# Gate and up packets as 16 matmuls, high weights against both input parts in 512 columns

## The edit

In a gate or up packet, the high weights are multiplied with the high and the low input part in one matmul of 512 columns, whose result takes a whole PSUM bank; the low weights are multiplied with the high input part into the first half of the bank. VectorE scales both halves of the gate bank, sums the halves into the gate tile, sums the halves of the up bank into the gate's bank, and goes on from there. The first feature tile of each block keeps the old form. Two semaphores are added (`gate_scaled`, `up_summed`).

```diff
--- before.py
+++ after.py
@@ -639,6 +639,8 @@
 
     gate_ps, up_ps = [k.ps[:, 4 + b, 0:SEQ] for b in range(2)], [k.ps[:, 6 + b, 0:SEQ] for b in range(2)]
     y = k.ps[:, 0:4, :]
+    both = lambda bank: k.ps[:, bank, :].rearrange("p (a t) -> p a t", a=2)
+    halves = lambda bank: k.ps[:, bank, :].rearrange("p (a t) -> p t a", a=2)
     base = FT * q
     if k.x_mode == "fed":
         k.copies += 2
@@ -681,27 +683,52 @@
         sum_squares(k, dve, r)
         norm_rstd(k, dve, r)
 
-        def one(b, f, n_gate, n_up, first=False):
+        def parts(b, f, h):
+
+            hh, hl = k.h[:, b, 0, :], k.h[:, b, 1, :]
+            dve.wait_ge(k.h_made, f)
+            dve.tensor_copy(hh, h).then_inc(k.h_high, 1)
+            dve.wait_ge(k.h_high, f)
+            dve.tensor_tensor(hl, h, hh.bitcast(F32), ALU.subtract).then_inc(k.h_ready, 1)
+
+        def first(f, n_gate, n_up):
 
             dve.wait_ge(k.tile_done, n_gate)
-
-            if not first:
+            dve.tensor_tensor(k.gate_t[:, 0, :], gate_ps[0], k.rstd[:, 0:SEQ], ALU.mult).then_inc(k.gate_ready, 1)
+            dve.engine_nop().then_inc(k.gate_scaled, 1)
+            dve.wait_ge(k.tile_done, n_up)
+            h = up_ps[0]
+            dve.tensor_tensor(h, h, k.rstd[:, 0:SEQ], ALU.mult).then_inc(k.up_made, 1)
+            dve.wait_ge(k.up_made, f)
+            dve.wait_ge(k.silu_ready, f)
+            dve.tensor_tensor(h, h, k.gate_s[:, 0, :], ALU.mult).then_inc(k.h_made, 1)
+            dve.engine_nop().then_inc(k.up_summed, 1)
+            parts(0, f, h)
+
+        def one(b, f, n_gate, n_up, second=False):
+
+            rstd = bcast(k.rstd[:, 0:SEQ], 2)
+            dve.wait_ge(k.tile_done, n_gate)
+
+            if not second:
                 dve.wait_ge(k.silu_ready, f - 2)
-            dve.tensor_tensor(k.gate_t[:, b, :], gate_ps[b], k.rstd[:, 0:SEQ], ALU.mult).then_inc(k.gate_ready, 1)
+            dve.tensor_tensor(both(4 + b), both(4 + b), rstd, ALU.mult).then_inc(k.gate_scaled, 1)
+            dve.wait_ge(k.gate_scaled, f)
+            dve.tensor_reduce(k.gate_t[:, b, :], halves(4 + b), AX_X, ALU.add).then_inc(k.gate_ready, 1)
             dve.wait_ge(k.tile_done, n_up)
 
-            h, hh, hl = up_ps[b], k.h[:, b, 0, :], k.h[:, b, 1, :]
+            h = gate_ps[b]
+            dve.wait_ge(k.gate_ready, f)
+            dve.tensor_reduce(h, halves(6 + b), AX_X, ALU.add).then_inc(k.up_summed, 1)
+            dve.wait_ge(k.up_summed, f)
             dve.tensor_tensor(h, h, k.rstd[:, 0:SEQ], ALU.mult).then_inc(k.up_made, 1)
             dve.wait_ge(k.up_made, f)
             dve.wait_ge(k.silu_ready, f)
             dve.tensor_tensor(h, h, k.gate_s[:, b, :], ALU.mult).then_inc(k.h_made, 1)
-            dve.wait_ge(k.h_made, f)
-            dve.tensor_copy(hh, h).then_inc(k.h_high, 1)
-            dve.wait_ge(k.h_high, f)
-            dve.tensor_tensor(hl, h, hh.bitcast(F32), ALU.subtract).then_inc(k.h_ready, 1)
-
-        one(0, base + 1, packet + 1, packet + 2, first=True)
-        one(1, base + 2, packet + 3, packet + 4, first=True)
+            parts(b, f, h)
+
+        first(base + 1, packet + 1, packet + 2)
+        one(1, base + 2, packet + 3, packet + 4, second=True)
         with dve.Fori(0, (FT - 2) // 4) as i:
             for j in range(4):
                 n = packet + 5 + 3 * j
@@ -724,9 +751,16 @@
 
             pe.wait_ge(k.lo_done, wait)
             hi, lo = (p.rearrange("p (c m) -> p c m", c=DC) for p in parts_of(k, n))
+            bank = (4, 6)[w] + b
             for c in range(DC):
-                last = matmul3(pe, (gate_ps, up_ps)[w][b], hi[:, c, :], lo[:, c, :],
-                               k.xs[:, 0, c, 0:SEQ], k.xs[:, 1, c, 0:SEQ], c == 0, c == DC - 1)
+                if c:
+                    pe.matmul(k.ps[:, bank, 0:SEQ], lo[:, c, :], k.xs[:, 0, c, 0:SEQ], start=False, stop=False,
+                              skip_group_check=True)
+                last = pe.matmul(both(bank), hi[:, c, :], k.xs[:, :, c, 0:SEQ], start=(c == 0), stop=(c == DC - 1),
+                                 skip_group_check=True)
+                if c == 0:
+                    pe.matmul(k.ps[:, bank, 0:SEQ], lo[:, c, :], k.xs[:, 0, c, 0:SEQ], start=False, stop=False,
+                              skip_group_check=True)
             last.then_inc(k.tile_done, 1)
 
         def down(b, n, wait, f, stop=False):
```

More of the change, by code:

```diff
@@ L2588, in name_semaphores @@
      k.ml_den, k.ml_exp, k.ml_hz, k.ml_ss, k.ml_s, k.ml_sq, k.ml_rms, k.ml_vcopied, k.ml_vt,
-     k.ml_vtc, k.ml_cc, k.ml_num, k.ml_sT, k.ml_inv, k.ml_tap, k.ml_kc, k.ml_gv, k.ml_o, k.mix_sum, k.mix_high, k.xs_free, k.x_copied, k.y_done, k.meta_scaled, k.meta_high, k.w_if_in, k.w_gate_made, k.meta_summed, k.sq_sum, k.gla_normed, k.gla_high) = (
+     k.ml_vtc, k.ml_cc, k.ml_num, k.ml_sT, k.ml_inv, k.ml_tap, k.ml_kc, k.ml_gv, k.ml_o, k.mix_sum, k.mix_high, k.xs_free, k.x_copied, k.y_done, k.meta_scaled, k.meta_high, k.w_if_in, k.w_gate_made, k.meta_summed, k.gate_scaled, k.up_summed, k.sq_sum, k.gla_normed, k.gla_high) = (
         sem(n) for n in """ml_conv ml_bd ml_xc ml_qkv ml_gate ml_act ml_gf ml_dve ml_mb ml_den ml_exp ml_hz
-        ml_ss ml_s ml_sq ml_rms ml_vcopied ml_vt ml_vtc ml_cc ml_num ml_sT ml_inv ml_tap ml_kc ml_gv ml_o mix_sum mix_high xs_free x_copied y_done meta_scaled meta_high w_if_in w_gate_made meta_summed sq_sum gla_normed gla_high""".split())
+        ml_ss ml_s ml_sq ml_rms ml_vcopied ml_vt ml_vtc ml_cc ml_num ml_sT ml_inv ml_tap ml_kc ml_gv ml_o mix_sum mix_high xs_free x_copied y_done meta_scaled meta_high w_if_in w_gate_made meta_summed gate_scaled up_summed sq_sum gla_normed gla_high""".split())
     (k.pr_s, k.pr_sc, k.pr_rcol, k.pr_t, k.pr_ht, k.pr_g, k.pr_e, k.pr_gate, k.pr_sqdone, k.px_bank) = (
```

## The program it belongs to

```python
SEQ, D_MODEL, D_FF, DEPTH = 256, 1024, 2816, 2

def swiglu(h, w_gate, w_up, w_down):
    return (jax.nn.silu(h @ w_gate) * (h @ w_up)) @ w_down

for i in range(DEPTH):
    x = x + 0.5 * swiglu(rmsnorm(x, ffn1_norm[i]), ffn1_w_gate[i], ffn1_w_up[i], ffn1_w_down[i])
    ...  # a mixer
    x = x + 0.5 * swiglu(rmsnorm(x, ffn2_norm[i]), ffn2_w_gate[i], ffn2_w_up[i], ffn2_w_down[i])
```

## Where the time went without the edit

| what | value |
| --- | --- |
| median of 3 runs | 2016.28 us (2016.1 to 2017.99) |
| the profiled execution: time, span | 2013.3 us, 2011.6 us |
| granted TensorE clock, mean | 0.992 of full speed |
| busy share of the span: TensorE, its weight loads | 92%, 72% |
| busy share: VectorE, ScalarE, GpSimd | 53%, 47%, 63% |
| share of the chain that ended last: TensorE, DMA, VectorE | 68%, 15%, 7% |

### One profiled run, no edit

The page is one execution under the profiler, slowest core; times in us unless marked ns, Lnnn a source line. Parts: engine busy times, 40 slices in busy tenths (PEclk is TensorE's granted clock), DMA queues, the critical chain, the costliest instruction groups (busy, mean ns, idle before and its releaser), DMA issues.

```text
span 2011.6 us, 32357 instructions
## 1 busy us (share of the span) xinstructions
PE 1845.1 (92%) x11438; PEld 1455.3 (72%) x11438; DVE 1061.6 (53%) x2368; ACT 953.0 (47%) x1785; POOL 1267.9 (63%) x724
## 2 busy tenths in 40 slices
PE   8999999999999999999999998988997877777787
PEld 7999889999999997899998877884452323222222
DVE  3222553222422287632247874658866777677664
ACT  5344655444543455654457343464544444444443
POOL 7888656888788875288878942476743443344432
PEclk9999999999999999999999998999999999999999
DMA  7566544666566654266654431469999999999997
GB/s 245 183 183 186 150 146 139 187 186 181 177 186 181 185 162 133 61 179 186 184 171 136 132 111 42 121 201 416 421 420 422 421 421 422 421 421 422 420 411 301
DMA packets 98270, 486.41 MB, mean 242 GB/s; under 512 B 11888, under 2 KB 12912, under 8 KB 65152
## 3 DMA queue, kind: packets, MB, share of 16 engines
q1 hardware_dynamic: 60304, 213.20, 35.6%
q0 software_dynamic: 36864, 268.45, 32.2%
q10 hardware_dynamic: 1008, 3.54, 0.5%
HBM read 484.10 MB, written 1.05 MB: 241 GB/s over the span
## 4 chain that ended last, share of the span: by engine, by line
PE 68%; DMA 15%; DVE 7%; ACT 6%; issue 3%; POOL 1%; DVEq 0%; ACTq 0%; POOLq 0%
PE ps L168 18%; PE ps L170 17%; PE ps L169 17%; DMA arena<-uv_tab,arena 15%; PE ps L2364 9%; DVE arena L2523 2%; ACT arena L2279 1%; PE ps L1651 1%; POOL arena L2414 1%; PE ps L1640 1%; ACT L2271 1%; ACT L2264 1%; ACT split L202 0%; ACT arena L2275 0%; PE ps L1642 0%
## 5 line engine op out<-in xcount | busy, mean ns | idle before, releaser
L512 POOL TENSOR_TENSOR split<-raw,split 128x1024 fp32r<-128x1024 f32 x365 | 873.8, 2399 | 350.7 <-ACT split L202 342.1
L202 ACT ACTIVATE split<-raw 128x1024 fp32r<-128x1024 f32 x398 | 420.5, 1059 | 598.2 <-PE ps L170 598.2
L168 PE MATMUL ps<-xs,split 128*128 128x256 f32 (+1 forms) x2272 | 650.3, 286 | 8.5 <-DVE xs L209 4.6
L169 PE MATMUL ps<-xs,split 128*128 128x256 f32 (+1 forms) x2272 | 641.1, 282 | 0.0
L170 PE MATMUL ps<-xs,split 128*128 128x256 f32 (+1 forms) x2272 | 640.8, 282 | 0.0
L2364 PE MATMUL ps<-arena 128*128 128x512 f32 x1024 | 497.7, 617 | 119.1 <-ACT arena L2279 118.8
L2414 POOL DMA_INDIRECT arena<-uv_tab,arena x256 | 275.8, 1077 | 341.9 <-PE ps L2364 321.0
L2364 PEld LDWEIGHTS ps<-arena 128*128 128x128 f32 x1024 | 179.1, 191 | 426.4 <-ACT arena L2279 281.8
L168 PEld LDWEIGHTS ps<-xs,split 128*128 128x128 f32 x2272 | 431.1, 190 | 25.6 <-issue 14.9
L170 PEld LDWEIGHTS ps<-xs,split 128*128 128x128 f32 x2272 | 431.7, 190 | 0.0
L169 PEld LDWEIGHTS ps<-xs,split 128*128 128x128 f32 x2272 | 429.3, 189 | 2.5 <-issue 2.2
(11 more groups left out here) (374 smaller groups left out, 1958.1 us busy)
## 6 DMA issues: line engine op xcount, KB each, us to landing
raw<-wstream SPq DMA_DIRECT2D x402, 512.0 KB, 3.6
arena<-uv_tab,arena POOLq DMA_INDIRECT x256, 15.2
arena<-small SPq DMA_DIRECT2D x1, 1195.0 KB
arena<-xT SPq DMA_DIRECT2D x1, 1024.0 KB, 5.6
arena<-keys ACTq DMA_DIRECT2D x1, 1024.0 KB, 6.6
arena<-rows ACTq DMA_DIRECT2D x1, 512.0 KB, 4.4
raw<-rows ACTq DMA_DIRECT2D x1, 512.0 KB, 8.2
out<-raw ACTq DMA_DIRECT2D x1, 512.0 KB, 7.8
```

The lines of the kernel that those rows point to most:

```text
L168: pe.matmul(out, w_hi, x_hi, start=start, stop=False, **kw)
L169: pe.matmul(out, w_hi, x_lo, start=False, stop=False, **kw)
L202: act.activation(parts_of(k, m)[0], raw_slot(k, m), ACT.Copy).then_inc(k.hi_done, 1)
L512: pool.tensor_tensor(lo, raw_slot(k, n), hi.bitcast(F32), ALU.subtract).then_inc(k.lo_done, 1)
```

## Timing with the edit

About level: a run takes 0.46% less time than it did.

The changed kernel takes 2006.13 us (median of 5 runs, 2002.98 to 2012.44), the kernel before 2016.18 us (5 runs, 2014.81 to 2017.99). The ratio is 0.9954 with a 95% interval of 0.9937 to 0.9971: faster by 0.5%. The forecast was 2009 us.

What follows compares the result with a forecast made beforehand. TensorE was taken to bound the kernel in the feed-forward blocks, its matmuls starting without a break. The terms summed as 2016.3 - 7.5 + 0.3, about 2009 us, with a range of 2004 to 2016.

Steps and rivals of the forecast that it cites:

- The columns stay, only the cost per matmul goes: Feed-forward gate and up packets: columns stay 24 times 256; one 512-column matmul takes 0.2322 us against 0.2378 for two.
- 0.045 us a packet: TensorE, feed-forward blocks: 0.0056 us saved per joined pair, eight times in each of 168 packets.
- The forecast of 7.5 us: TensorE's saving over 168 new-form packets, 42 in each of four blocks, all on the path setting the end.
- VectorE's three added passes of 0.70 us cost nothing: Feed-forward tiles: three 512-column passes replace one of 256, 1.7 us more in an 8.5 us period busy for about 2.1.
- Its chain after the up packet: VectorE, up packet to split tile: grows to about 2.7 us, must fit under a 2.86 us down packet at block end.
- the give-back: At the end of a block, VectorE's longer chain gives back less than 1 us; the sum adds 0.3 us.
- GpSimd not held up by VectorE's wide passes: Feed-forward splits: GpSimd keeps 0.4 us idle per packet; splits of 2.40 us beside today's passes speak against a hold-up.
- the strongest rival: VectorE's 512-column passes stretch GpSimd splits to 3.10 us, 0.25 us for 252 packets, near 2080 us; slower had chance 0.09.
- The parts outside the blocks stay as they are: Mixers and other parts outside the feed-forward blocks: unstated assumption; the forecast sum has no term for them.
- the 7.2 us forecast: Whole kernel: the net of 7.5 us saved on TensorE and 0.3 us added back, from 2016.3 us.

Runs made afterwards that it cites:

- the second comparison: The unchanged changed kernel run again beside the kernel before on the same chip, with a second profile: 2008.94 us against 2018.42, ratio 0.9954 (0.9936 to 0.9972).

## Looking back

### Why the prediction was right, with two of its terms off

The main cause of the 0.5% is what was forecast. TensorE bounds the feed-forward blocks without a break, and eight matmuls fewer per gate or up packet, at the same number of columns, shorten each of the 168 packets by 0.056 us (a gate and an up packet together from 5.691 to 5.578 us), 9.4 us in all. With TensorE's 24 matmuls put back and VectorE's new work kept, the kernel took as long as before (ratio 1.0003, 0.9993 to 1.0013; the first block 176.86 us against 176.82), and with only the up packets in the new form the first block lost exactly half (176.82 to 175.75 us, against 174.60 with both). Each matmul has a weight load of its own, so eight loads go with the eight matmuls; which of the two the saved time belongs to is not shown.

- **The columns stay, only the cost per matmul goes: right.** Two matmuls of 256 columns took 2 x 118.6 ns, one of 512 takes 231 ns, which gives 6.3 ns per matmul and 0.438 ns per column. With the low-weight matmuls widened to 384 and 320 columns, a gate and an up packet took 6.274 us where this line gives 6.262 and a line without a fixed part 6.232. The Trainium skill ("TensorE: Matmul & The Clock Gate", section "Wait — 56ns, not 53.3ns?") states N / 2.4 plus about 2.5 ns; an estimate by it puts the gain at 8 x 2.5 ns x 168 = 3.4 us. The trace does not agree: the measured slope and the fixed part are both larger here, and the measurement decides.
- **0.045 us a packet: too small, the term that was mis-sized.** The forecast took 5.6 ns for each pair of matmuls joined, 237.8 ns in the block against 232.2 for one of 512 columns in a mixer; it measured 7.0 ns. The 512-column matmul took 230.8 ns in its new place, and the low-weight matmuls beside it came down from 118.6 to 117.9 ns; the pair before took 237.1 ns over the whole block. A small difference of two paces was read from two different stages of the kernel, where 1 ns is already a sixth of it. The forecast of 7.5 us was low by 1.9 us. (The prediction's 2.86 us for 24 matmuls of 0.1189 us should read 2.85; nothing hangs on it.)
- **VectorE's three added passes of 0.70 us cost nothing: right.** It went from 46 us of busy time in the first block's 177 us to 80 in 175, the 1.7 us more per feature tile that were forecast. Its chain after the up packet was forecast at 2.7 us and took 2.54, under the down packet of 2.87, ending 0.12 us before the last down packet starts; the give-back was forecast at under 1 us, and what shows at the first block's end is 0.04 us.
- **GpSimd not held up by VectorE's wide passes: right.** A split took 2.40 us before and after (2399 and 2401 ns on average), so the strongest rival, splits stretched to 3.10 us and an end near 2080 us, did not come about.
- **The parts outside the blocks stay as they are: missed.** The prediction took it for granted. TensorE's granted clock fell to half there in a place where it had not before: the stick-breaking mixer, which lies between the third and the fourth block, took 162.1 us in both profiles of the changed kernel and 160.4 us in both of the kernel before. The fall comes after a stretch of 1.50 us in which TensorE is idle, and that stretch is the same in both kernels. In these profiles 1.7 us goes back, so that the two misses nearly cancel: 9.4 - 1.7 = 7.7 us, beside the 7.2 us forecast. That the two lie so close is in part luck. The whole kernel gained about 9.3 us (ratio 0.9954), with room for 5.6 to 12.9 us in the second comparison, and does not tell 7.7 from 9.4. It fits the kernel with only the up packets in the new form: 4.7 - 1.7 = 3.0 us, within its interval of 0 to 3.8 us, which 4.7 is not.

Open is why the clock falls in that mixer. It did in all five profiles with 512-column matmuls in the blocks (four different kernels, 1.7 to 4.2 us of loss) and in none of three without (two kernels). Each profile is one execution, so how often it falls there is not known. The blocks ahead of it are of other lengths in the kernels with the fall than in those without, so its idle stretch comes at another moment; whether that moment or the wide form itself decides was not tried, for instance by shifting the mixer with a wait in the kernel before.

### What to carry to other kernels

Where TensorE runs without a break, count its matmuls as well as its columns: two matmuls with the same weights are worth joining into one of 512 columns, here 7 ns each time, 0.056 us per packet for eight joined pairs, if another engine has time for the extra sum. Do not go the other way under 256 columns: cutting one of 256 into two of 128 cost 0.106 us here. A gain of half a per cent can be read to 0.05 us in the stretch where it arises, when the total varies by several microseconds.

### What the runs showed of the hardware

- Matmuls of 128 columns, each with its own weight load and in pairs between wide ones, took 112 ns on average, one of 256 columns 118 to 119 ns: half the columns saved some 6 ns. Where the matmuls were narrow the weight loads started about 110 ns apart. With every low-weight matmul cut into two of 128 columns a packet took 3.637 us against 2.845 in the kernel before, 133 of the 136 us by which that kernel was slower.
- With this kernel's fp32r operands the time per added column from 256 to 512 was 0.44 ns at a granted clock of 1.00.
- The granted clock outside the blocks varies between executions of one kernel: over the last part, from the fourth block to the end, the kernel before took 966.5 us in one profile and 969.9 in the other, the changed one 971.7 and 969.7.
